# Two trunk layers on one core: output and down projections token-major, norms pipelined per token tile

### Which function is being tuned?

```python
def _trunk_layer(x, ctx, mod_x, mod_c, p, cos, sin, last):
    ...
    mix_x = _merge(px['gates'], (pool_x, mlstm_x, attn_x), p)      # ends in  y @ p['w_out']
    x = _post_norm(x, g1 * mix_x, p['ln1_g'], p['ln1_b'])          # LN(alpha*x + y)*g + b
    x = _post_norm(x, g2 * _swiglu(_modulate(x, sh2, sc2), p), p['ln2_g'], p['ln2_b'])
    ...                                                            # the same for ctx if not last
def _modulate(x, shift, scale):
    return _layer_norm(x) * (1.0 + scale) + shift
def _swiglu(h, p):
    return (jax.nn.silu(h @ p['w_ffn_gate']) * (h @ p['w_ffn_up'])) @ p['w_ffn_down']
```

### What was edited?

The two projections become token-major. PE holds a 128 x 128 block of activations (one k-block, one token tile) and streams 512 columns of the weight row, twice, so a tile of tokens needs two PSUM banks and comes out as token rows. Nothing is turned back. The weight arrays are laid out as rows (`layer_tiles`). The gate is now a row: ACT sends the gate columns to DRAM and fetches them as rows broadcast over the partitions (`send_gates`, `fetch_gates`), and DVE multiplies PSUM by that row and adds (`residual`).

`closing` is the output projection and each layer's last down group: tiles 0 and 1 stream over the k-blocks, the split weights are kept in SBUF (k = 2 and up), then tiles 2, 3, ... run from the kept weights. The norms follow per tile: `closing_norms` on DVE and ACT is one written order of `residual`, square sums, gain, second square sums, `normalise2`, modulation, `halves`; PE puts each tile's transposes between the products of later tiles. POOL's `gain` goes. `piece` makes the first two weight blocks of the next stage on two tiles of tokens at a time. The barriers around these stages go; semaphores per tile take their place.

`streamed` is the down projection of groups 0 and 1. In layer 1 four tiles fill all eight banks. In layer 0 the tiles run as (0, 1, 2) and (3, 4, 5), and the weights come by twice but for the last two, six tiles more per group. The modulation columns of layer 0 lie differently: two per FFN block as before, ten in one run ahead of the residual adds of groups 0 and 1, four ahead of the first closing. In the FFN loops SP loads both weight tiles first and then the two tiles of `w_mod`. The pooling of layer 1 gets other room in SBUF, and its first two inputs are copied out inside `closing_norms`.

```diff
+            def tile_product(t, k, half, k_blocks, a, w, banks, begin, end):
+                a_hi, a_lo = a
+                hi, lo = (columns(z)[:, 512 * half:512 * (half + 1)] for z in w)
+                ts = slice(t * P, (t + 1) * P)
+                for n, (x, y) in enumerate(((a_hi, hi), (a_hi, lo), (a_lo, hi))):
+                    mm = nc.tensor.matmul(ps[:, banks[half], :], x[:, k, ts], y, start=begin and n == 0,
+                                          stop=end and n == 2)
+                return mm
...
+            def streamed(l, blocks):
...
+                if l < DEPTH - 1:
+                    groups = ((0, 1, 2), (3, 4, 5))
+                    banks = {0: (4, 5), 1: (6, 7), 2: (2 * f, 2 * f + 1), 3: (2 - 2 * f, 3 - 2 * f), 4: (4, 5), 5: (6, 7)}
+                else:
+                    groups = ((3, 0, 1, 2),)
+                    banks = {0: (4, 5), 1: (6, 7), 2: (1, 3), 3: (0, 2)}
...
+                    order = list(range(blocks)) if gi == 0 else [blocks - 2, blocks - 1] + list(range(blocks - 2))
...
+                                if n == 0 and half == 0:
+                                    if t in (2, 3):
+                                        pe.wait_ge(blk_out, c.now(blk_done))
+                                    elif gi:
+                                        pe.wait_ge(tm_free, before + t - 3)
...
+                        if gi or len(groups) == 1 or k < blocks - 2:
+                            mm.then_inc(w_used, c.sig(w_used))
```

PE around the closings (`at` is the tile behind which, or half a tile before which, the transposes stand):

```diff
-                projection(KB, h_hi, h_lo, lambda k: pe.wait_ge(y_split, merged - KB + 1 + k))
-                arrive(pe, c)
-                norm_turns(l)
-                arrive(pe, c)
+                def turns_beside_output(at):
+                    if at == 2.5:
+                        turn(xn[0])
+                    elif at == 3:
+                        turn(xn[1])
+                        if lt == LT:
+                            turn(xn[0])
+                    elif at == 4:
+                        turn(xn[0])
+                    elif at == 5:
+                        turn(xn[1])
...
+                closing(l, 0, turns_beside_output)
+                piece(b, turned, (0, 1), lt, first=True)
+                if lt == LT:
+                    turn(xn[1])
+                    piece(b, turned, (2, 3), lt, last=True)
+                else:
+                    turn(xn[0])
+                    piece(b, turned, (2, 3), lt)
+                    turn(xn[1])
+                    piece(b, turned, (4, 5), lt, last=True)
```

ACT in `closing_norms`, and DVE in `residual` and the middle groups:

```diff
+                table(ACT.Sqrt)
+                spread1(0, squares)
+                spread1(1, squares)
+                spread2(0, squares, store)
+                spread2(1, squares, store)
+                normalise2(0, xn, turned)
+                spread1(2, squares)
+                modulate(l, shift, scale, 0, mod32)
...
+                if next_high == 1:
+                    high_when_used(0)
+                    high_when_used(1)
+                normalise2(2, xn, turned)
...
+                spread1(4, squares)
+                modulate(l, shift, scale, 3, mod32)
+                spread2(4, squares)
+                normalise2(4, xn, turned)
+                modulate(l, shift, scale, 4, mod32)
+                spread1(5, squares)
+                spread2(5, squares)
...
+                link(nc.scalar.activation(squares[:], res[:, t, :], ACT.Square, bias=neg_mean1[:, t:t + 1],
+                                          accum_out=square1[:, t:t + 1]))
+                nc.scalar.activation(root1[:, t:t + 1], square1[:, t:t + 1], ACT.Sqrt, scale=1.0 / D,
+                                     bias=eps[:]).then_inc(root1_done, c.sig(root1_done))
...
+                    ins = v.tensor_tensor(junk[:], ps[:, banks[0]:banks[0] + 2, :].rearrange("p a b -> p (a b)"),
+                                          row[:, s, :], ALU.mult)
...
+                ins.then_inc(tm_free, c.sig(tm_free))
...
+                    if with_mods:
+                        mods += FIRST_MODS
+                        for k in range(DOWN_MODS):
+                            modulation(mods + k, k % 2)
+                        mods += DOWN_MODS
```

More of the change, by code:

```diff
@@ L452, in _, with low @@
             c = Count()
+            def low(j, dst):
+                for part in (slice(0, HALF), slice(HALF, KB)):
+                    pool.wait_ge(hi_done, c.next(hi_done))
+                    hi, lo = dst
+                    nc.gpsimd.tensor_tensor(lo[:, part, :], raw[j][:, part, :], hi[:, part, :].bitcast(F32),
+                                            ALU.subtract).then_inc(lo_done[j], c.sig(lo_done[j]))
             def low_halves(tiles):
@@ new lines, in piece @@
+            def piece(b, turned, tiles, lt, first=False, last=False):
+                t0, size = tiles[0] * P, len(tiles) * P
+                q, at_ = (0, t0) if t0 < SEQ else (1, t0 - SEQ)
+                pe.wait_ge(h_ready, turned + 2 * (tiles[-1] + 1))
+                for j in range(2):
+                    if first:
+                        cut(j)
+                        pe.wait_ge(tm_free, c.now(tm_done) - lt + (max(3, lt - 1) if j == 0 else 4))
+                    for k in range(KB):
+                        if first and k == HALF:
+                            cut(j)
+                        for i, (w, x) in enumerate(((w_hi, h_hi), (w_hi, h_lo), (w_lo, h_hi))):
+                            mm = nc.tensor.matmul(ps[:, 2 * ((b + j) % 2) + q, at_:at_ + size], w[j][:, k, :],
+                                                  x[:, k, t0:t0 + size], start=k == 0 and i == 0,
+                                                  stop=k == KB - 1 and i == 2)
+                    if last:
+                        mm.then_inc(blk_done, c.sig(blk_done))
@@ L576, in _ @@
             pe.wait_ge(late_in, LATE_ALL)
-            norm_turns(0)
+            for t in range(NT):
+                turn(xn_first[:, t, :])
             arrive(pe, c)
@@ L922, in _, with turns_beside_down @@
                         c.leave(passes)
-                    split = c.next(f_split, blocks)
-                    projection(blocks, f_hi, f_lo, lambda k: pe.wait_ge(f_split, split - blocks + 1 + k))
-                arrive(pe, c)
-                if l == 0:
-                    norm_turns(0)
-                    arrive(pe, c)
+                    if g < 2:
+                        before = c.now(tm_done)
+                        streamed(l, blocks)
+                        pe.wait_ge(tm_free, before + (4 if l < DEPTH - 1 else 1))
+                if l < DEPTH - 1:
+                    xn, turned = norm2[0], c.now(xt_done)
+                    def turns_beside_down(at):
+                        if at >= 3 and at == int(at):
+                            turn(xn[int(at - 3) % 2])
+                    b0 = c.now(blk_done)
+                    closing(l, 1, turns_beside_down)
+                    piece(b0, turned, (0, 1), NT, first=True)
+                    turn(xn[1])
+                    turn(xn[0])
+                    piece(b0, turned, (2, 3), NT, last=True)
+                else:
+                    closing(l, 1, lambda at: None)
         @block.scalar
@@ L1811, in _ @@
-                for t in range(lt):
-                    dve.wait_ge(x_in[t], c.next(x_in[t], 16))
-                residual(ALPHA, GATE2 if l == 0 else None, layer=0, sums=True)
-                c.next(blk_out, KB)
-                over(dve, c)
-                both_norms(lt)
-                over(dve, c)
+                f = c.now(blk_out) % 2
+                near, far = (2 * f, 2 * f + 1), (2 - 2 * f, 3 - 2 * f)
+                closing_banks = {0: (4, 5), 1: (6, 7), 2: near, 3: far, 4: near, 5: (6, 7)}
@@ new lines, in _, with with_x @@
+                mods = MODS_FIRST + 3 * KB
+                if l == 0:
+                    for k in range(W_MODS):
+                        modulation(mods + k, k % 2)
+                    mods += W_MODS
+                dve.wait_ge(gate_in, c.next(gate_in, 16 * len(chunks)))
+                def with_x(t):
+                    dve.wait_ge(x_in[t], c.next(x_in[t], 16))
+                    residual(t, ALPHA, g1_row, closing_banks[t], sums=True)
+                closing_norms(lt, with_x, norm1)
```

674 lines of the change are left out of this document (421 added, 253 removed).

### Where does the old version spend its time?

How to read it: one execution, slowest core, us unless ns; L and a number is a source line. 1 busy time by engine, 2 the same in 40 slices (tenths; PEclk the granted TensorE clock), 3 DMA queues, 4 the chain that set the end, 5 groups by cost and what they waited for, 6 DMA issues and landing times. The chain is left out here.

```text
span 2825.1 us, 38067 instructions
## 1 busy us (share of the span) xinstructions
PE 2534.5 (90%) x13180; PEld 2104.1 (74%) x13180; DVE 1259.2 (45%) x2582; ACT 916.1 (32%) x1951; POOL 920.3 (33%) x632
## 2 busy tenths in 40 slices
PE   5999989979999949999999948997989996899996
PEld 5867678868887838888888836766777875688884
DVE  7545444454444675645532274444552233322223
ACT  3234323333322242222222242442433433333223
POOL 0310011214444224424433332001216654344444
PEclk9989589989999969999999968888999998899998
DMA  5200001113323313333321122001102223122222
GB/s 228 83 24 8 8 31 38 42 39 111 108 96 120 141 38 131 130 113 122 124 88 58 62 77 73 16 8 38 53 23 86 93 97 104 60 95 91 89 89 83
DMA packets 65517, 220.07 MB, mean 78 GB/s; under 512 B 7808, under 2 KB 8320, under 8 KB 65152
## 3 DMA queue, kind: packets, MB, share of 16 engines
q1 hardware_dynamic: 57600, 195.06, 20.5%
q10 hardware_dynamic: 7808, 23.54, 2.3%
HBM read 214.38 MB, written 4.19 MB: 77 GB/s over the span
## 5 line engine op out<-in xcount | busy, mean ns | idle before, releaser
L461 POOL TENSOR_TENSOR w_lo<-raw,w_hi 128x512 fp32r<-128x512 f32 x608 | 868.2, 1450 | 1839.4 <-ACT w_hi L949 1839.3
L518 PE MATMUL ps<-h_hi,w_hi 128*128 128x512 f32 (+1 forms) x2464 | 751.9, 361 | 39.4 <-DVE h_lo L1781 12.9
L949 ACT ACTIVATE w_hi<-raw 128x512 fp32r<-128x512 f32 x608 | 350.1, 624 | 1306.3 <-PE ps L518 1259.3
L518 PE MATMUL ps<-h_lo,w_hi 128*128 128x512 f32 (+1 forms) x2464 | 747.9, 360 | 0.0
L518 PE MATMUL ps<-h_hi,w_lo 128*128 128x512 f32 (+1 forms) x2464 | 746.0, 359 | 0.0
L518 PEld LDWEIGHTS ps<-h_hi,w_hi 128*128 128x128 f32 x2464 | 414.1, 193 | 114.1 <-issue 26.5
L518 PEld LDWEIGHTS ps<-h_hi,w_lo 128*128 128x128 f32 x2464 | 412.2, 192 | 68.6
L518 PEld LDWEIGHTS ps<-h_lo,w_hi 128*128 128x128 f32 x2464 | 412.7, 192 | 66.4
L1833 DVE TENSOR_TENSOR prod<-gated,value 128x768 f32<-128x768 f32 (+1 forms) x44 | 40.4, 918 | 371.4 <-ACT value L962 371.4
L1802 DVE SCALAR_TENSOR_TENSOR res<-res,ps 128x512 f32 x96 | 54.6, 597 | 247.3 <-PE ps L564 235.5
L518 PE MATMUL ps<-f_hi,w_hi 128*128 128x512 f32 (+1 forms) x528 | 163.1, 363 | 1.8 <-DVE f_lo L1838 1.8
(11 more groups left out here) (213 smaller groups left out, 3110.3 us busy)
## 6 DMA issues: line engine op xcount, KB each, us to landing
raw<-w_tiles SPq DMA_DIRECT2D x240, 512.0 KB, 3.3
mod_raw<-w_mod SPq DMA_DIRECT2D x80, 512.0 KB, 4.6
raw<-w_tiles SPq DMA_DIRECT2D x48, 256.0 KB, 2.6
first_raw<-w_mod SPq DMA_DIRECT2D x16, 512.0 KB, 7.1
raw<-w_tiles SPq DMA_DIRECT2D x16, 384.0 KB, 3.0
res<-x_lat ACTq DMA_DIRECT2D x8, 512.0 KB, 10.8
inv<-pool_inv ACTq DMA_DIRECT2D x8, 400.0 KB, 3.7
c_rows<-c_lines ACTq DMA_DIRECT2D x2, 1024.0 KB, 6.1
```

Of the source, the lines that this page charges most:

```text
L461: nc.gpsimd.tensor_tensor(w_lo[j][:, part, :], raw[j][:, part, :], w_hi[j][:, part, :].bitcast(F32), ALU.subtract).then_inc(lo_done[j], c. ...
L518: mm = nc.tensor.matmul(ps[:, 2 * buf + q, 0:size], w[slot][:, w0 + k, :], a[:, k, t0:t0 + size], start=n == 0, stop=n == 3 * k_blocks - 1)
L949: nc.scalar.activation(w_hi[slot][:, part, :], raw[slot][:, part, :], ACT.Copy).then_inc(hi_done, c.sig(hi_done))
```

### How long did it take before?

| | |
|---|---|
| Median of 3 runs | 2821.58 us (2821.06 to 2821.90) |
| Span of the profiled execution | 2825.1 us |
| Busy: PE, PEld | 2534.5 us (90%), 2104.1 us (74%) |
| Busy: DVE, ACT, POOL | 1259.2 (45%), 916.1 (32%), 920.3 (33%) |
| Matmuls | 13180 |
| Mean granted TensorE clock | 0.927 |
| DMA | 220.07 MB, mean 78 GB/s |

### What did the forecast say?

TensorE was taken to bound the kernel except in holes, mostly waits for `xn`. Gains 34.9 - 5.4 + 36 + 25.5 + 9 + 18 = 118 us gave 2704 us by the runs, range 2652 to 2754.

### Faster or slower?

The kernel now needs 3.0% less time.

The changed kernel takes 2723.89 us (median of 4 runs, 2722.39 to 2756.99) where the kernel before takes 2821.32 (median of 4, 2811.17 to 2821.9): a ratio of 0.970, 95% interval 0.9645 to 0.9763. The forecast was 2704 and a gain of 118 us; the gain is 97.4 us, and as will be seen only 60 to 80 us of it are the change's own. The direction and the range held; the sum behind the forecast, set against the same stretches of the two profiles, was 39 us too high. Over all executions the kernel before took 2794.8 to 2831.1 us (38 of them, mean 2810.2) and the changed kernel 2722.4 to 2757.0 (five, mean 2732.6): 78 us between the means.

The account below looks back on a forecast made before the run.

Parts of the forecast that it names:

- A: Layer 0's output projection, norm and first two weight blocks behind: 144.2 us to become 109.3, a gain of 34.9.
- E: Layer 1's output projection, norm and first two weight blocks behind: 107.7 us to become 82.2, a gain of 25.5.
- C: Layer 0's closing down projection into layer 1: 124.4 us to become 87.0, gain 37.4, taken as 36.
- bounded, taken at nothing: Gate rows sent to DRAM and back in 4-byte pieces: priced between 0 and 3 us, counted as nothing.
- weight supply: TensorE waiting for split weights in the first pass of the output projections: some 2.6 us in layer 0, 2 in layer 1.
- The copy-out in (3): Third weight block behind a norm waits for ScalarE's splits and first copy-out: 3.5 us in layer 0, clock included.
- Double passes: Layer 0's first two down projections, weights passing twice: 77.1 us each against 74.5, a loss of 5.4 in all.
- If the columns were free it would be a gain of 7 each: Layer 0's first two down projections: each would gain 7 us if VectorE's modulation columns cost nothing.
- The slower rival: Weight supply governs the double passes, 8.7 us a tile instead of 4.14, kernel at 2830 us; chance 0.06.
- the rival of 0.04: ScalarE loads a table at each switch between square and root, 1.28 us a load, kernel at 2752 us; chance 0.04.
- The chain: Rival: a tile's VectorE chain takes 11 to 12 us instead of 9, first in stretch C, kernel at 2750; chance 0.15.
- Clean cover: Rival: half of the about 80 us of remaining waits go because the chains mesh better, kernel at 2664 us; chance 0.20.

Follow-up runs that it names:

- sends_third: Changed kernel plus a repeated send of layer 0's first gate rows at the start of its closing down projection; that stretch took 99.9 us.
- gates_early: Changed kernel with gate-row sends moved earlier, into the merge loop and two block pairs ahead; span 2720.9 us, layer-0 output 111.3, layer-1 output 78.0.
- gates_x_late: On top of `gates_early`, residual loads issued behind the last weight split; layer-0 output 115.6 us, layer-1 output 76.0.
- spread_behind: Changed kernel with six of ten modulation columns per double pass moved to the last FFN group, first modulation loads behind the third weight pair; passes 76.2 and 71.0 us.
- best3: Changed kernel with earlier gate sends (layer 1's inside attention), layer 1's residual loads late, columns spread behind weights, early pooling splits; median 2699.01 us, 0.957 of before.
- tail_high: Changed kernel with ScalarE splitting pooling-block weights earlier in the turn to layer 1; closing down projection and what follows 149.4 us against 155.7 and 152.7.
- the combined versions: Three kernels joining earlier gate sends, late residual loads, spread columns and early pooling splits on the changed kernel; medians 2696.3, 2690.38 and 2699.01 us.

### Why was the prediction right or wrong?

**The bound and the mechanism: right.** The waits for `xn` were the holes, token-major multiplication costs what it did, the transposes back are gone, and the norms hide behind TensorE except for the last tiles. Of the waits walked: before A's last turn 4.65 us (forecast 5), before its last piece 3.33 (4); in E 5.76 (6.3) and 3.75 (3.7); C's turn 4 5.68 (7.3; the 2 us before its turn 3 are not there). The middle passes came out at 45.6 (45.8), the end at 48.3 (47.5), E at 85.7 (82.2).

**The gates, "bounded, taken at nothing": the step that failed most.** I asked only whether the row comes back in time for its reader, and it does. I didn't ask what the transfer does to the loads beside it. The Trainium skill, page "DMA: Bandwidth & Descriptors", Specifications, was on the table with its 512 B for line rate, and I used it for the speed of the sends alone. The runs agree with it and show more: the sends land in 9.3 to 13.5 us, and neighbours of 512 KB in A, in E and in `sends_third` take 9.6 to 15.9. So "weight supply", 2.6 us in A and 2 in E, measured 9.4 and 7.2; `gates_early` gave 6.6 and 7.7 us of A and E back. Of the rest of A's supply wait (5.3), `gates_x_late` puts half (2.7) on the wait for `y_split` in ScalarE's order ahead of two landed tiles, a step that the change moved and I didn't price; 2.6 stay open.

**The copy-out in (3): a wait that isn't there.** 3.5 us in A and in E. The first block of the last piece ends 2.9 us before the second, and its evacuation lies in that. By luck it offset part of the former.

**TensorE's work and clock in A.** I had 92.1 and 3.4 for the clock (2.0, and 1.4 inside the 3.5); TensorE was busy for 100.5 at a granted clock of 0.87, and waited for 17.35 where I had 13.8. Each wait of 3 to 6 us brings a stretch at half clock behind it, and there are four of them in A. In `gates_early`, with one wait fewer, busy falls to 98.0 and the clock rises to 0.90.

**Double passes: mechanism right, size wrong.** I had 77.1 each, from 7.9 us of residual wait, and noted that VectorE's columns, their loads and the weights share a queue. Measured were 89.0 and 85.6: residual waits 5.9 and 6.1, and on top 8.5 and 5.0 us for `w_lo`, which I had at nothing since a split of 3.5 us and a load of 3.3 "barely" fit into 4.14 us a tile. They do fit; the second pass of `spread_behind` (71.0 us) and both passes of `best3` (72 and 71) show it. What fails is that SyncE issues weight tiles in turn behind modulation loads that wait for VectorE. I had worked out that queue for the columns' time and not for the weights' own. "If the columns were free it would be a gain of 7 each" looks too high: with four columns left it is 2.4 to 3.5, and TensorE's busy time alone, 68.6 us in `best3`, would leave 5.9; a pass without columns was not run. The slower rival (supply by contention, 8.4 us a tile) never came near: the waits are two or three in a pass, not all through.

**Stretch C: the length right by luck, and wrong behind.** 88.4, as taken. But its terms don't agree: the waits inside are 11.7 us (2.6 for weights, 3.4 for a residual that I had not walked, 5.7 before turn 4), where I had 17.8 without the clock, and TensorE is busy for 72.6 where I had 66.2 and 3 for the clock. And the first blocks behind it take 67.3 us in place of 59.5, so 7.8 of the 36 go again: 3.76 and 4.06 us of wait for `w_lo`, and some clock. I had closed the sum at the stretch's edge; what ScalarE splits for the next stage stood behind the norm of the last tile. `tail_high` shows the first wait to be that, and the second to be the pooling's.

**The other rivals.** No table load stands between square and root (the rival of 0.04), from ScalarE's timeline in C:

```profile
1599.45 1.17 ACT L1201 ACTIVATE norm_squares<-res,neg_mean 128x1024 bf16<-128x1024 f32 x1
1600.49 0.22 ACT L1201 ACTIVATION_READ_ACCUMULATOR norm_squares<-res,neg_mean 128x1 f32 x1
1600.74 0.29 ACT L1203 ACTIVATE root<-square,eps 128x1 f32<-128x1 f32 x1
```

The chain didn't govern: in C VectorE is busy 52.3 of 88.4 us. Clean cover (2664) wanted half of the waits to mesh away by themselves; one of the walked ones did (C's turn 3) and the copy-outs, while larger ones came, and the combined versions, which remove them one by one, reach 2690 to 2699.

**Attention's clock.** 19 us of the measured gain were in no step, and could not be; they are the difference of two executions. Without them the gain would be 79 by the stretches, 2742 by the forecast's own account: still in the range, but 38 above the forecast instead of 20. That the total came so near is thus luck in part: double passes, A, C with its followers and E fell short by 18, 9, 8 and 3.5 us, and the attention's clock gave half of that back.

**Slips in the sum.** They are small: 77.1 less 74.5 is 2.6 a pass and not 2.7, and the 250 GB/s asked for would be 283 by the prediction's own rates (a tile of 0.52 MB each 4.14 us and another each 3.35). The double passes moved 143 and 131 GB/s in the mean.

### What carries over to other kernels?

A transfer is to be priced by what it does to those beside it, not only by when its reader wants it; a transfer like these sends, however few kilobytes it is in all, is put where no load is wanted, or avoided. On a queue that one engine issues in order, each load inherits the waits of all ahead of it: write out that order for both kinds of loads before calling a supply rate enough, and go on with the sum past the edge of the stretch. And where total times scatter by tens of microseconds, compare stretches of the profiles, not totals.

### What did the runs show of the hardware?

- While two sends of 1024 pieces of 4 bytes go to DRAM, the 16 DMA engines move 0 to 67 GB/s for some 10 us; the 512 KB weight loads issued beside them land in 10.2 us (A) and 14.6 (`sends_third`), and in 9.6 beside one such send (E), instead of 3.3 to 4.1. It isn't so at every place: beside the one send in layer 1's first middle pass the weight loads landed in 5.7 us and TensorE didn't wait, and in layer 0's merge loop the sends cost TensorE nothing (start of stretch A 898.08 against 898.15).
- Layer 0's attention takes 165 to 170 us in some executions and 184 to 189 in others, at a granted clock of 0.82 to 1.00 or of 0.50 to 0.61 in the windows 293:331 and 331:350, for the same instructions and in both kernels.
- A wait of 3 to 6 us of TensorE is followed by products at half clock: the start-to-start time of a 512-wide product is 0.43 us there and 0.23 later. From TensorE's timeline behind stretch C:

```profile
1632.83 0.80 PE L566 MATMUL ps<-h_hi,w_hi 128*128 128x512 f32 x1 [3.76 <-POOL w_lo L514]
...
1635.99 0.63 PE L566 MATMUL ps<-h_lo,w_hi 128*128 128x512 f32 x1
1636.42 0.63 PE L566 MATMUL ps<-h_hi,w_lo 128*128 128x512 f32 x1
...
1639.43 0.39 PE L566 MATMUL ps<-h_hi,w_hi 128*128 128x512 f32 x1
1639.65 0.39 PE L566 MATMUL ps<-h_lo,w_hi 128*128 128x512 f32 x1
```
